# Layer 1 of a two-layer decoder: another order of scores, gates and projections, and eight copies per head pair moved to ScalarE

### Which function is being tuned?

```python
def stick_breaking_attention(q, k, v):          # padded to blocks of 128; scale = 64 ** -0.5
    for i in range(nb):
        kend = (i + 1) * BLOCK
        z = jnp.einsum('bqhd,bkhd->bhqk', qp[:, i * BLOCK:kend], kp[:, :kend]).astype(jnp.float32) * scale
        valid = (kpos >= META_PAD) & (kpos < qpos)
        log_beta = jax.nn.log_sigmoid(z)
        log_1m = jnp.where(valid, jax.nn.log_sigmoid(-z), 0.0)
        after = lax.cumsum(log_1m, axis=3, reverse=True) - log_1m
        a = jnp.where(valid, jnp.exp(log_beta + after), 0.0)
        outs.append(jnp.einsum('bhqk,bkhd->bqhd', a.astype(v.dtype), vp[:, :kend]))

def stick_breaking_mixer(h, w_in, w_out):
    q, k, v, g = _split(h @ w_in, SB_SPLITS)
    ...
    return (o.reshape(b, l, SB_WIDTH) * jax.nn.silu(g)) @ w_out

# trunk: h = h + rms_norm(mixer(rms_norm(h, pre)), post), layer 0 then layer 1
```

### Which lines change?

Four things are changed in layer 1, all for head pairs after the first. The second scores of turn u + 3 are issued at the end of the last step of turn u, behind its carry, where those of turn u + 2 had been issued in the first step of turn u, behind the projection. The order of the projections becomes gates, keys, queries, values, and starts one step later; the three passes of each gate on ScalarE are spread over listed steps. Values of two groups are projected into the two halves of bank 7 and copied out together. The four 512-column key groups and four query groups are copied out of PSUM by ScalarE, behind its exponential of the sums, and no longer by VectorE.

```diff
-GROUPS1 = ([('k', n) for n in range(3)] + [('g', n) for n in range(3)] + [('q', n) for n in range(3)] + [('v', m) for m in range(5)]
-           + [('g', 3), ('q', 3), ('k', 3), ('k', 4)] + [('v', m) for m in range(5, 9)])
+GROUPS1 = ([('g', n) for n in range(4)] + [('k', n) for n in range(4)] + [('q', n) for n in range(4)] + [('v', m) for m in range(4)]
+           + [('k', 4)] + [('v', m) for m in range(4, 9)])
...
+def on_scalar(k):
+
+    kind, n = GROUPS1[k]
+    return kind == 'q' or (kind == 'k' and n < 4)
+
+
+def evicted_with(k):
+
+    kind, n = GROUPS1[k]
+    if kind != 'v' or n == 8:
+        return [k]
+    return [k - 1, k] if n % 2 else []
...
-UNIT0 = 0
-
-
-GATE_FIRST = UNIT0 + UNITS.index((group_index(1, 'g', 0), 1)) + 1
-GATE_STEP = [GATE_FIRST + 3 * n for n in range(3)] + [UNIT0 + UNITS.index((group_index(1, 'g', 3), 1)) + 1]
+UNIT0 = 1
+
+
+GATE_STEPS = [[6 + 8 * n, 9 + 8 * n, 11 + 8 * n] for n in range(3)] + [[29, 31, 33]]
...
-def scored_at(g):
+def scored_at(g, place):
 
     u = turn_of(g)
-    last = g == turn_steps(u)[-1]
-    first = g == turn_steps(u)[0]
-    out = turn_steps(u + 2)[1:] if first and u + 2 < 8 * NM else []
-    return out + (turn_steps(u + 3)[:1] if last and u + 3 < 8 * NM else [])
+    return turn_steps(u + 3)[place:place + 1] if g == turn_steps(u)[-1] and u + 3 < 8 * NM else []
...
                 if kind == 'v':
                     nk = 128 if n < 8 else 8
+                    col = 256 * (n % 2) if c else 0
                     for r in range(2):
                         for kc in range(8):
-                            m_ = e.matmul(out=bank(bk)[0:nk, r * 128:(r + 1) * 128],
+                            m_ = e.matmul(out=bank(bk)[0:nk, col + r * 128:col + (r + 1) * 128],
...
-            for g in range(4):
+            for g in range(5):
                 scores(g)
             for g in range(8 * NS):
                 c, i = g // NS, g % NS
                 sums(g)
                 if c < 7 and 0 <= i - UNIT0 < len(UNITS):
                     k, hf = UNITS[i - UNIT0]
-                    if hf != 1:
+                    if hf != 1 and not (kind_of(k) == 'v' and evicted_with(k) == [k - 1, k]):
                         pe.wait_ge(s_ev, NG * (c + 1) + k)
                     project(c + 1, k, hf, 7)
-                for h in scored_at(g):
+                for h in scored_at(g, 0):
                     scores(h)
                 if g >= 1:
                     weighted(g - 1)
                 carry(g)
+                for h in scored_at(g, 1):
+                    scores(h)
...
+            def take_out(c, k):
+
+                kind, n = group(c, k)
+                ac.wait_ge(s_pj, NG * c + k + 1)
+                ac.wait_ge(s_o, values_before(NS * (c - 1)) if c >= 2 else 0)
+                if kind == 'q':
+                    e.activation(out=qT1s[c % 2][:, 512 * n:512 * n + 512], in_=bank(7), func=AF.Copy, scale=0.125).then_inc(s_ev, 1)
+                else:
+                    e.activation(out=kT1s[c % 2][:, 2 * n:2 * n + 2, :, :], in_=bank(7).rearrange('p (m k r) -> p m r k', m=2, r=2),
+                                 func=AF.Copy).then_inc(s_ev, 1)
...
                     for g in turn_steps(u)[x:x + 1]:
                         expo_sums(g)
+                        c, i = g // NS, g % NS - UNIT0
+                        if c < 7 and 0 <= i < len(UNITS) and UNITS[i][1] == 1 and on_scalar(UNITS[i][0]):
+                            take_out(c + 1, UNITS[i][0])
                         for c, n, op in gate_work(g, 0):
                             sigmoid(c, n, op)
...
+                elif c and n < 8:
+                    m_ = e.tensor_copy(out=v1s[st_][:, n - 1:n + 1, :, :], in_=bank(bk).rearrange('p (m r d) -> p m r d', m=2, r=2))
+                    m_.then_inc(s_ev, 2)
+                    return
...
-                    if c < 7 and 0 <= i - UNIT0 < len(UNITS) and UNITS[i - UNIT0][1] != 0:
+                    if (c < 7 and 0 <= i - UNIT0 < len(UNITS) and UNITS[i - UNIT0][1] != 0 and evicted_with(UNITS[i - UNIT0][0])
+                            and not on_scalar(UNITS[i - UNIT0][0])):
                         evict(c + 1, UNITS[i - UNIT0][0], 7)
```

More of the change, by code:

```diff
@@ L153, in halves_of, with kind_of @@
     return (0, 1) if kind in 'gq' or (kind == 'k' and n < 4) else (2,)
+def kind_of(k):
+    return GROUPS1[k][0]
+def on_scalar(k):
[6 more added lines that the diff above has]
+    return [k - 1, k] if n % 2 else []
 def group_index(c, kind, n):
@@ L211, in gate_work @@
     found = [(0, GATE_STEP0.index(i), op) for op in range(3)] if c == 0 and i in GATE_STEP0 else []
-    return found + [(c + 1, n, i - first) for n, first in enumerate(GATE_STEP) if 0 <= c < 7 and 0 <= i - first < 3]
+    return found + [(c + 1, n, steps.index(i)) for n, steps in enumerate(GATE_STEPS) if 0 <= c < 7 and i in steps]
 def values_before(g):
```

### Where does the old version spend its time?

How to read it: one execution, slowest core, us unless ns; L and a number is a source line. 1 busy time by engine, 2 the same in 40 slices (tenths; PEclk the granted TensorE clock), 3 DMA queues, 4 the chain that set the end, 5 groups by cost and what they waited for, 6 DMA issues and landing times.

```text
span 1354.1 us, 25789 instructions; the slowest of 8 cores (1343.8 to 1354.1 us)
## 1 busy us (share of the span) xinstructions
PE 1105.4 (82%) x8369; PEld 498.3 (37%) x8496; DVE 879.1 (65%) x1068; ACT 913.1 (67%) x1343; POOL 562.7 (42%) x412
## 2 busy tenths in 40 slices
PE   2687977887988666789888898988898989987797
PEld 1333432333435234234344343343343433432243
DVE  2444364455364324479888788898898888888733
ACT  2767363364364422598898898998988888979733
POOL 2000152062150402355464554554555545545456
PEclk9888988999998778999999999999999999988699
DMA  9961540340330751620020010200200200050023
GB/s 202 181 119 48 125 131 32 79 147 9 89 125 21 194 95 47 125 32 2 1 33 1 10 24 1 32 1 2 32 2 4 30 2 1 1 187 1 1 94 155
DMA packets 58224, 81.93 MB, mean 61 GB/s; under 512 B 15568, under 2 KB 44496, under 8 KB 58096
## 3 DMA queue, kind: packets, MB, share of 16 engines
q1 hardware_dynamic: 40640, 61.06, 15.3%
q0 software_dynamic: 17456, 19.24, 10.0%
HBM read 70.04 MB, written 20.45 MB: 67 GB/s over the span
## 4 chain that ended last, share of the span: by engine, by line
PE 41%; ACT 21%; issue 16%; DVE 11%; POOL 4%; DMA 3%; SPq 2%; ACTq 1%; DVEq 0%; POOLq 0%
ACT arena L1223 7%; PE ps L729 7%; PE ps L898 6%; PE ps L891 5%; PE ps L979 4%; ACT arena L1234 4%; PE ps L952 4%; PE ps L1003 4%; DVE arena L1491 3%; SPq L525 2%; POOL arena L704 2%; PE ps L958 2%; DVE arena L1352 2%; ACT ps L1243 2%; PE ps L990 2%
## 5 line engine op out<-in xcount | busy, mean ns | idle before, releaser
L684 POOL TENSOR_TENSOR arena<-arena 128x1024 f32<-128x1024 f32 (+1 forms) x152 | 345.2, 2271 | 348.3 <-DVE arena L1480 240.3
L1491 DVE TENSOR_TENSOR arena<-arena,ps 128x1024 bf16<-128x1024 f32 (+1 forms) x296 | 354.7, 1198 | 37.6 <-ACT ps L1243 27.5
L1223 ACT ACTIVATE arena<-ps 128x1024 f32<-128x1024 f32 x288 | 293.9, 1021 | 55.1 <-PE ps L952 31.0
L898 PE MATMUL ps<-arena 128*128 128x512 bf16 (+1 forms) x815 | 199.0, 370 | 15.3 <-DMA arena<-w 10.4
L1243 ACT ACTIVATE ps<-ps 128x512 f32<-128x512 f32 (+1 forms) x296 | 171.6, 580 | 38.1 <-PE ps L979 22.6
L729 PE MATMUL ps<-arena 128*128 128x512 bf16 (+3 forms) x828 | 172.8, 356 | 24.5 <-DVE arena L1343 7.7
L1480 DVE SCALAR_TENSOR_TENSOR arena<-arena 128x1024 f32<-128x1024 f32 (+1 forms) x152 | 181.6, 1195 | 12.7 <-ACT arena L1223 9.0
L979 PE MATMUL ps<-arena 128*128 128x512 bf16 x273 | 108.7, 398 | 63.0 <-ACT arena L1234 54.3
L1234 ACT ACTIVATE arena<-arena 128x1024 bf16<-128x1024 f32 x144 | 150.9, 1048 | 0.7 <-POOL arena L684 0.7
L1003 PE MATMUL ps<-arena 128*64 128x256 bf16 x1152 | 134.8, 296 | 9.1 <-DVE arena L1491 7.3
L952 PE MATMUL ps<-arena 64*128 64x256 bf16 x1152 | 116.3, 280 | 18.6 <-DVE arena L1491 15.6
(11 more groups left out here) (131 smaller groups left out, 1391.4 us busy)
## 6 DMA issues: line engine op xcount, KB each, us to landing
arena<-x SPq DMA_DIRECT2D x32, 512.0 KB, 5.1
arena<-w POOLq DMA_DIRECT2D x13, 1024.0 KB, 16.9
hd<-arena SPq DMA_DIRECT2D x17, 512.0 KB, 2.9
arena<-hd SPq DMA_DIRECT2D x16, 512.0 KB, 11.6
out<-arena SPq DMA_DIRECT2D x16, 512.0 KB, 2.7
arena<-arena SPq DMA_DIRECT2D x32, 135.0 KB, 3.6
arena<-wout POOLq DMA_DIRECT2D x2, 2048.0 KB, 30.3
x1d<-arena SPq DMA_DIRECT2D x12, 256.0 KB, 2.9
```

What stands on the lines that cost most here:

```text
L684: e.tensor_tensor(out=sx[u % 2][0:p, 0:x, 0:w], in0=eb[0:p, 0:x, 0, 0:w], in1=eb[0:p, 0:x, 1, 0:w], op=ALU.add).then_inc(s_s, 1)
L898: m_ = e.matmul(out=bank(bk)[:, 0:nt], lhsT=w1b[c % 2][:, kc, col:col + 128], rhs=xnT1[:, kc, t0:t0 + nt], start=kc == 0, stop=kc == 7)
L1223: e.activation(out=e_sb[u % 3][:, x, :, :, :], in_=zs.rearrange('p (s r q) -> p s r q', s=2, r=2), func=AF.Exp).then_inc(s_e, 1)
L1491: e.tensor_tensor(out=out, in0=e_sb[u % 3][0:p, place_in_turn(g), :, :, 0:w], in1=X.unsqueeze(2).to_broadcast([p, 2, 2, w]), op=ALU.mult). ...
```

### How fast was the old version?

| | before |
|---|---|
| time, median of 3 runs (lowest to highest) | 1357.05 us (1354.93 to 1379.93) |
| profiled execution: its time, its span | 1355.71 us, 1354.1 us |
| TensorE matmuls (PE) | 1105.4 us, 82% of the span |
| ScalarE (ACT) | 913.1 us, 67% |
| VectorE (DVE) | 879.1 us, 65% |
| GpSimd (POOL) | 562.7 us, 42% |
| from 820 to 920 us, inside layer 1: PE, ACT, DVE, POOL busy | 89.42, 86.74, 85.80, 54.08 us of 100 |
| granted TensorE clock in that stretch | 0.98 of full speed |

### Did it help?

New time over old: 1.0169, so slower.

The changed kernel takes 1379.55 us (median of 4 runs, 1376.67 to 1381.38) against 1356.57 us (median of 4 runs): 1.0169 times the time before, 95% interval 1.0151 to 1.0188. It was forecast faster, at 1337 us, and it is slower. The times and ratios in this document leave out executions in which a die ran at a lowered clock; of the run with all copies put back only 1356.13 us (the profiled one) and 1366.12 us were left, so it has no ratio.

A forecast was written before the change was run, and what follows sets the result against it. The prediction took ScalarE to set the pace in layer 1's head pairs. From 1357 us it took 45 for score waits, added 33 for copies and took 8 for idle time: 1337 us, range 1312 to 1361.

The forecast's parts named there:

- The price of the copies: Layer 1, ScalarE: eight copies per pair at 587 ns add 33 us over seven pairs; about 8 us credited to idle time.
- I expect about 5.6 us of that to go: Layer 1: of ScalarE's 6.7 us per pair waiting for score matmuls, 5.6 us goes by issuing second scores earlier; 45 us total.
- The strongest way to the other side: Layer 1: TensorE, 88% busy, stays late with scores, waits persist, copies lengthen every turn they stand in; 1390 us.

### Why was the prediction wrong?

**The main cause of the slowdown: the eight copies per head pair on ScalarE.** In the changed kernel with the last pair's scores in their old place, moving the copies back to VectorE alone took the time from 1372.46 to 1351.62 us: 20.8 us of the 23.0 us that the change loses (1379.55 - 1356.57). They stand in eight turns of each pair (a turn is two steps, from one logarithm to the next). ScalarE idled only 3.13 us in those eight turns without the copies; with them the turns took 41.48 us, no longer 38.05. Each copy lies between the last exponential of the sums and the next logarithm, ScalarE does them in that order, and TensorE's next sums wait for the logarithm: 18.3 us in 400 us with the copies on ScalarE, 1.2 us with all of them put back on VectorE. The Trainium skill ("Perfetto Trace Analysis", section on the Tensor Engine instruction) calls ScalarE's queue strictly first in, first out; the traces agree, with the logarithm behind one of these copies starting 4.86 us after the one before it, and 4.29 us in the same turn without the copy.

**The price of the copies was nearly right.** The prediction put them at 33 us, less 8 us that would fall into idle time: 25 us net. They cost 20.8 us. A copy took 598 ns on ScalarE, 587 ns had been assumed. The Trainium skill ("VectorE: DVE Perf Modes", section on the TRN2 errata) gives PSUM-to-SBUF costs of 172 cycles plus the columns at 1.2 GHz for ScalarE and 120 plus the columns at 0.96 GHz for VectorE; an estimate from that is 570 and 658 ns for 512 columns. The rows have 598 and 690 ns. So each copy is shorter on ScalarE, and the kernel is still slower for it: in the eight turns ScalarE had 3.13 us free for 4.8 us of copies, while VectorE still idled 1.97 us there with the copies on it. The price hangs on the turns: in the kernel before, with nothing else changed, the same eight copies made it 1.0056 times as long (1364.53 against 1355.23 us), as four of them fell into turns in which ScalarE idled 0.45 to 1.09 us.

**The step that failed: "I expect about 5.6 us of that to go", 45 us over eight pairs, for ScalarE's wait for scores.** With the copies back on VectorE, the rest of the change was worth nothing (1356.13 us, one execution, against 1354.46 us of the kernel before beside it), and with the last pair's scores put back too it gained 3.2 us (1351.62 against 1354.78 us beside it). The wait itself went as forecast, from 32.5 to 9.6 us in 400 us. Its time did not come back. With the scores moved alone, the kernel took 1361.21 us; ScalarE's idle time before the score exponentials fell from 32.5 to 9.4 us, and that before the exponentials of the sums rose from 19.2 to 37.8 us, 30.9 us of it in 71 waits for the sums themselves (10.9 us in 17 waits before). TensorE does its matmuls in the program's order, and in about half of the turns it wasn't waiting for the logarithm at all (35 waits in a stretch of 79 turns before the change): there the second scores now run ahead of the sums and hold them back. In one turn with the scores moved alone the logarithm ended at 844.51 us, and TensorE did the carry and the second scores before it began the sums at 845.17. TensorE did wait less for the logarithm, 6.8 us and not 26.3, but its whole idle time was small: counting matmuls and weight loads, it stood 7.55 us of a 91.09 us pair before, and 5.79 us with the scores moved. A pair became 0.33 us shorter, not 5.6. The prediction saw ScalarE as the engine that sets the pace; ScalarE idled 11.57 us of that pair, so TensorE was the fuller of the two, and they answered to each other.

**What the forecast left out: the last pair.** It has no projections, so TensorE has less to do there (in the kernel before, on the slowest core, busy 63.41 us of the last pair's 85.60), and the granted clock is lower. With the second scores in their old place (five kernels, with the copies or without) it took 84.2 to 85.1 us at a granted clock of 0.77 to 0.79 of 2.4 GHz (means of the eight cores); with the scores moved (five kernels) 90.4 to 93.2 us at 0.62 to 0.70. Putting the last pair's scores back alone took that pair from 90.58 to 84.18 us, and the changed kernel from 1379.55 to 1372.46 us.

**The strongest way to the other side came near in part.** The prediction named 1390 us if the score waits persisted and the copies lengthened every turn they stand in. The copies lengthened six of their eight turns, by 0.35 to 0.80 us; the score waits went, and waits for the sums came in their place. The chance given to a slowdown above 2% was 0.06, and the measured loss is 1.7%, outside the range of 1312 to 1361 us.

**A rival that falls.** TensorE stands 1.5 us for ScalarE at the corner, the first step of each pair, in the changed kernel, and a stretch at 1.2 GHz follows. A run that moved one corner turn's scores back did not remove that stand, so it cannot tell what the stand costs. But with the copies back on VectorE the stand was there as well, at the same granted clock of 0.97 over the middle pairs, and a pair took 90.54 us, not 93.47. Of single pairs, those at a granted clock of 0.98 took 93.03 us with the copies on ScalarE and 90.01 without, those at 0.96 took 94.05 and 91.33.

**What stays open.** The lower clock may hide a part of what the rest of the change gives: at 0.98 a pair took 91.79 us in the kernel before and 90.01 with the copies put back, but before, 31 of the 48 middle pairs (six on each of eight cores) ran at 1.00 (90.44 us), and none with the copies put back did. Why the new kernel has that stretch at 1.2 GHz in every pair was not tried, nor what in the last pair's activity lowers the clock. The new order of projections and gates was not run by itself. With the scores in their old place and the copies on ScalarE, the new order took 96.27 us per middle pair and the old one 92.27; with the scores moved and the copies on VectorE the two took 90.54 and 90.76. So the order costs 4.0 us in one setting and nothing in the other, and why is not shown; a part goes with the clock, as in the first setting pairs at 1.00 took 94.51 and 92.23 us.

### What carries over to other kernels?

When two engines that feed each other are both some 90% full, a named wait between them is not time to be had: ask what the moved work will now stand in front of. The smaller of the two engines' whole idle times is no more than an outer bound (here 7.55 us per pair); a forecast near it, as 5.6 us was, claims that most of that engine's gaps close. An operation that is shorter on another engine still costs its full length there if that engine is full in the very turns where it lands, so read idle time turn by turn: the same eight copies cost 1.2 us per pair where four of them met turns with idle time enough, and 2.9 us where two did. Leave such work on the engine that has room in those turns, which was VectorE.

### What was not expected of the hardware?

The granted TensorE clock reacted to the mere order of the same matmuls. Two cores of one execution with the scores moved alone show what that is worth in the last pair (from its first logarithm to its last exponential of sums; busy us of each engine, then the granted clock, DMA share and GB/s):

```profile
1193.90:1291.50 97.60, 82.46 (x409) 21.41 (x409) 66.69 (x64) 70.99 (x91) 42.31 (x18) 0.53 0.15 54
...
1191.90:1280.80 88.90, 68.44 (x409) 20.12 (x409) 66.87 (x64) 70.48 (x91) 42.38 (x18) 0.72 0.16 55
```

The kernel before, the same stretch on its slowest core:

```profile
1199.80:1285.40 85.60, 63.41 (x401) 19.50 (x409) 66.89 (x64) 70.77 (x91) 42.38 (x18) 0.76 0.20 64
```

ScalarE's work is the same in all three, 70 to 71 us; TensorE's busy time grows from 63 to 82 us as the clock falls from 0.76 to 0.53, and the pair grows by 12 us. What lowers the clock there is not shown. In the pairs with projections the same shows in small: in the run with the scores alone, pairs 2 to 7 took 89.7 to 90.2 us at a granted clock of 1.00 and 91.1 to 91.6 us at 0.98.
